# A depthwise convolution on TensorE in 32x32 blocks of the array, two channel groups side by side

## What was changed

Blocks of the array.

A group's Toeplitz matrix is zero except between equal channels. The change takes four channels of a group (32 rows) at a time: the matrix becomes 128 rows by 32 columns, four blocks, and each shift of a group four matmuls of 32 rows by 32 columns on tiles of the array. Two groups go side by side: the first on the diagonal tiles into bank 6, the second on tiles turned by one block into bank 7, so its rows come back by two transfers instead of one. A `conv(m)` now computes a pair; the first pair of a burst stands in the middle of its unit (before k tile 4), the second after it. Each pair waits until the pair before has been read. The counts of semaphores follow.

```diff
@@ -44,8 +44,9 @@
 
 
 
-PH, GC = 8, 16
+PH, GC, QC = 8, 16, 4
 NG = P // GC
+CONV_OUTS = NG + NG // 2
 REACH = 1 + (HIST + PH - 1) // PH
 HP = PH * (REACH - 1)
 PCOL = REACH - 1 + TP // PH
@@ -54,7 +55,6 @@
 YCOL = UCOL - (REACH - 1)
 NM = T // PH
 MN = NM // NT
-TOEP = REACH * P
 RING = 5
 BURST = 4
 FIRST_BURST = 3
@@ -232,11 +232,12 @@
         take = carve(high)
         hst = take(CT, NB, HP)
         take = carve(high[:, T:])
-        toep = take(RING, REACH, P)
+        toep = take(RING, REACH, QC * PH)
         take = carve(high[:, 5 * T:])
         shifted = take(CT * NG, REACH * PH)
         taps_rev = take(CT, CW)
-        same = take(GC)
+        same16 = take(GC)
+        same = take(QC)
         last_u = take(CT, HP)
         take = carve(mid)
         cos, sin, za, zs = take(T), take(T), take(T), take(T)
@@ -814,9 +815,10 @@
 
                 if n == 0:
                     pool.wait_ge(taps_in, 16 * PH)
+                    pool.wait_ge(pads, 2)
                 if n >= RING:
                     pool.wait_ge(conv_sum, n - RING + 1)
-                full = [P, REACH, GC, PH]
+                full = [P, REACH, QC, PH]
                 nc.gpsimd.tensor_tensor(
                     toep[:, n % RING, :, :].rearrange("p a (c f) -> p a c f", f=PH),
                     shifted[:, n, :].rearrange("p (a f) -> p a f", f=PH).unsqueeze(2).to_broadcast(full),
@@ -1140,21 +1142,24 @@
             token_sums(AX_R0, 0)
             unit(1, 2, 1, None)
 
-            def conv(n):
-
-                j, g = divmod(n, NG)
-                bank, at = 6 + n % BURST // 2, 256 * (n % 2)
-                if n == 0:
+            def conv(m):
+
+                j, g = divmod(2 * m, NG)
+                if m == 0:
                     pe.wait_ge(aux_read, AX_KROPE)
                 if g == 0:
                     pe.wait_ge(u_in[j], 16 * NG)
-                pe.wait_ge(toep_done, n + 1)
-                if n >= BURST:
-                    pe.wait_ge(conv_read, n // 2 - 1)
+                pe.wait_ge(toep_done, 2 * m + 2)
+                if m:
+                    pe.wait_ge(conv_read, m)
                 for a in range(REACH):
-                    r = mm(psum[:, bank, at:at + YCOL], toep[:, n % RING, REACH - 1 - a, :], uy[:, j % 2, g, a:a + YCOL],
-                           start=a == 0, stop=a == REACH - 1)
-                r.then_inc(conv_sum, 1)
+                    for d in range(2):
+                        for i in range(GC // QC):
+                            rows_, to = slice(32 * i, 32 * i + 32), 32 * ((i + d) % 4)
+                            r = mm(psum[to:to + 32, 6 + d, 0:YCOL], toep[rows_, (2 * m + d) % RING, REACH - 1 - a, :],
+                                   uy[rows_, j % 2, g + d, a:a + YCOL], start=a == 0, stop=a == REACH - 1,
+                                   tile_position=(32 * i, to), skip_group_check=True)
+                r.then_inc(conv_sum, 2)
 
             def rope(n, i, b, src):
 
@@ -1179,6 +1184,8 @@
                          13: {2: (AX_Q3, 0), 3: (AX_Q3, 1), 4: (AX_Q3, 2)}}.get(u, {})
 
                 def ready(k):
+                    if 0 <= u - FIRST_BURST < CT * NG // BURST and k == KT // 2:
+                        conv(2 * (u - FIRST_BURST))
                     if u == 11 and k == 1:
                         pe.wait_ge(conv_read, CT * NG // 2)
                     if k in turns:
@@ -1191,8 +1198,7 @@
                 unit(u % 2, u + 1, u, u - 1, beside(u))
                 b = u - FIRST_BURST
                 if 0 <= b < CT * NG // BURST:
-                    for n in range(BURST * b, BURST * (b + 1)):
-                        conv(n)
+                    conv(2 * b + 1)
                 for i in range(NT):
                     if u == 11:
                         ln_sums(i)
@@ -1844,7 +1850,9 @@
             dve.wait_ge(mats_in, 16)
             V.memset(shifted[:, :, :], 0.0)
             V.memset(hst[:, :, :, 0:HP - HIST], 0.0)
-            V.tensor_reduce(same, ident.rearrange("p (c f) -> p c f", f=PH), AX, ALU.add).then_inc(pads, 1)
+            V.tensor_reduce(same16, ident.rearrange("p (c f) -> p c f", f=PH), AX, ALU.add).then_inc(pads, 1)
+            dve.wait_ge(pads, 1)
+            V.tensor_reduce(same, same16.rearrange("p (i c) -> p c i", c=QC), AX, ALU.add).then_inc(pads, 1)
             for k in range(KT):
                 rest(0, k, k + 1)
                 add_squares(0, k)
@@ -2564,10 +2572,10 @@
                 act.wait_ge(evicted, 2 * j + 2)
                 A(zs, zs, ACT.Sigmoid).then_inc(sig_done, 1)
                 act.wait_ge(u_done, j + 1)
-                act.wait_ge(pads, 2)
+                act.wait_ge(pads, 3)
                 act.wait_ge(hist_set, CT)
                 if j >= 2:
-                    act.wait_ge(conv_in[j - 2], 16 * NG)
+                    act.wait_ge(conv_in[j - 2], 16 * CONV_OUTS)
                 for g in range(NG):
                     dma(uy[:, j % 2, g, :], ud[GC * g:GC * (g + 1), j, :, :]).then_inc(u_in[j], 16)
                 u = ud[:, j, :, :]
@@ -2583,7 +2591,7 @@
                 for m in range(BURST // 2 * b, BURST // 2 * (b + 1)):
                     j, g = divmod(2 * m, NG)
                     act.wait_ge(conv_sum, 2 * m + 2)
-                    src = psum[:, 6 + m % 2, :].rearrange("p (h n) -> p h n", h=2)
+                    src = psum[:, 6:8, 0:UCOL]
                     dst = uy[:, j % 2, g:g + 2, 0:NM]
                     A(dst[:, :, 0:TP // PH], src[:, :, 0:TP // PH], ACT.Copy)
                     A(dst[:, :, TP // PH:NM].rearrange("p h (b w) -> p h b w", b=NB),
@@ -2591,11 +2599,15 @@
                       ACT.Copy).then_inc(conv_read, 1)
                 if b % 2:
                     act.wait_ge(conv_read, BURST // 2 * (b + 1))
-                    for g in range(NG):
+                    for g in range(0, NG, 2):
                         dma(ud[GC * g:GC * (g + 1), j, :, 0:NM], uy[:, j % 2, g, 0:NM]).then_inc(conv_in[j], 16)
+                    for g in range(1, NG, 2):
+                        own, turned = GC * g, QC * PH
+                        dma(ud[own:own + 3 * QC, j, :, 0:NM], uy[turned:P, j % 2, g, 0:NM]).then_inc(conv_in[j], 16)
+                        dma(ud[own + 3 * QC:own + GC, j, :, 0:NM], uy[0:turned, j % 2, g, 0:NM]).then_inc(conv_in[j], 16)
 
             def conv_bias(j):
-                act.wait_ge(conv_in[j], 16 * NG)
+                act.wait_ge(conv_in[j], 16 * CONV_OUTS)
                 A(ud[:, j, :, 0:NM], ud[:, j, :, 0:NM], ACT.Identity, bias=cols[:, C_CB + j:C_CB + j + 1])\
                     .then_inc(bias_done, 1)
 
@@ -2710,7 +2722,7 @@
 
             def sample_in(h, b):
                 s = b % NCS
-                act.wait_ge(conv_in[s], 16 * CS_USES * h + (16 * (b // NCS) + 16 * NG))
+                act.wait_ge(conv_in[s], 16 * CS_USES * h + (16 * (b // NCS) + 16 * CONV_OUTS))
                 dma(csl[:, s, :], t["mem_in"][h, b]).then_inc(u_in[s], 16)
 
             def first_head_in():
@@ -2885,7 +2897,7 @@
             for k in OUTS:
                 dma(x[:, k, :], t["x_spill"][k]).then_inc(x_in[k], 16)
             for s in range(NCS):
-                act.wait_ge(conv_in[s], 16 * CS_USES * MH + 16 * NG)
+                act.wait_ge(conv_in[s], 16 * CS_USES * MH + 16 * CONV_OUTS)
             act.wait_ge(cp_out, 16 * MH + ONE)
             ffn(1, B_OUT1, AX_R3)
 
```

## The program it belongs to

```python
z = hn @ w_in
glu_a, glu_g = jnp.split(z[..., A_Q + 2 * A_KV:], 2, axis=-1)
u = glu_a * jax.nn.sigmoid(glu_g)
u_ext = jnp.concatenate([conv_hist.astype(u.dtype), u], axis=1)
c = jax.nn.silu(layernorm(causal_dwconv(u_ext, cw, cb), lng, lnb))
y = jnp.concatenate([o.reshape(bsz, t, A_Q), c], axis=-1) @ w_out

def causal_dwconv(u_ext, w, b):
    out = lax.conv_general_dilated(u_ext, w[:, None, :].astype(u_ext.dtype), window_strides=(1,),
                                   padding='VALID', dimension_numbers=('NWC', 'WIO', 'NWC'),
                                   feature_group_count=u_ext.shape[-1])
    return out + b.astype(out.dtype)
```

## The kernel as it stood

| | before |
|---|---|
| median of 3 runs | 2671.95 us (2671.38 to 2672.68) |
| profiled execution | 2667.71 us, span 2665.8 us |
| TensorE matmul busy | 2592.5 us (97% of the span) |
| VectorE, ScalarE, GpSimd busy | 65%, 36%, 57% |
| mean granted TensorE clock | 0.992 |
| TensorE's share of the chain that ended last | 83% |

### One profiled run, no edit

How to read it: one execution, slowest core, us unless ns; L and a number is a source line. 1 busy time by engine, 2 the same in 40 slices (tenths; PEclk the granted TensorE clock), 3 DMA queues, 4 the chain that set the end, 5 groups by cost and what they waited for, 6 DMA issues and landing times.

```text
span 2665.8 us, 44321 instructions
## 1 busy us (share of the span) xinstructions
PE 2592.5 (97%) x17441; PEld 2509.1 (94%) x17441; DVE 1729.4 (65%) x2301; ACT 957.2 (36%) x1830; POOL 1516.9 (57%) x1527
## 2 busy tenths in 40 slices
PE   7999999999999999999999999989999999999997
PEld 7998789999999999999989898978999999999997
DVE  5216955766668777787546464654776666877776
ACT  4112643433334443442413323142433333434334
POOL 6542523777778887862322321343476666888873
PEclk9999989999999999999999999999999999999998
DMA  6321021333346433432133241433133334644332
GB/s 197 68 60 42 2 106 50 133 148 146 141 150 236 143 140 136 147 119 67 37 108 34 76 85 56 97 115 127 58 141 141 142 141 163 227 138 147 136 131 93
DMA packets 162942, 308.23 MB, mean 116 GB/s; under 512 B 61756, under 2 KB 77116, under 8 KB 161968
## 3 DMA queue, kind: packets, MB, share of 16 engines
q1 hardware_dynamic: 87808, 243.19, 27.0%
q10 hardware_dynamic: 74656, 61.22, 7.9%
q0 software_dynamic: 272, 0.98, 0.1%
HBM read 204.18 MB, written 95.85 MB: 113 GB/s over the span
## 4 chain that ended last, share of the span: by engine, by line
PE 83%; DVE 8%; DMA 2%; issue 2%; ACT 2%; POOL 2%; ACTq 0%; SPq 0%; DVEq 0%; POOLq 0%
PE psum L1028 46%; PE psum L973 20%; PE psum L1392 5%; PE psum L1155 2%; PE psum L1434 1%; PE psum L1000 1%; PE psum L1468 1%; PE psum L1474 1%; PE psum L1424 1%; PE psum L1236 1%; DVE low L1796 1%; PE psum L1277 1%; DMA out_qk_s<-high 1%; DVE low L2135 1%; DVE a_lo L1635 1%
## 5 line engine op out<-in xcount | busy, mean ns | idle before, releaser
L763 POOL TENSOR_TENSOR w_lo<-w_raw,w_hi 128x256 fp32r<-128x256 f32 (+1 forms) x478 | 438.9, 930 | 243.1 <-ACT w_hi L2355 243.0
L1028 PE MATMUL psum<-a_hi,w_hi 128*128 128x288 f32 x2032 | 434.6, 295 | 2.4 <-DVE low L1796 1.3
L1028 PE MATMUL psum<-a_lo,w_hi 128*128 128x288 f32 x2032 | 433.2, 295 | 0.0
L1028 PE MATMUL psum<-a_hi,w_lo 128*128 128x288 f32 x2032 | 433.2, 295 | 0.0
L1796 DVE TENSOR_TENSOR low<-low,psum 128x576 f32<-128x576 f32 x441 | 330.5, 750 | 153.8 <-PE psum L1028 151.3
L2355 ACT ACTIVATE w_hi<-w_raw 128x256 fp32r<-128x256 f32 (+1 forms) x478 | 210.3, 456 | 528.5 <-POOL w_raw L777 356.7
L1028 PE MATMUL psum<-op_h,w_hi 128*128 128x288 f32 x2040 | 354.1, 296 | 6.7 <-DVE low L1796 6.4
L1028 PEld LDWEIGHTS psum<-a_hi,w_hi 128*128 128x128 f32 x2032 | 326.0, 188 | 4.4 <-DVE low L1796 2.9
L1028 PEld LDWEIGHTS psum<-a_hi,w_lo 128*128 128x128 f32 x2032 | 326.3, 188 | 0.0
L1028 PEld LDWEIGHTS psum<-a_lo,w_hi 128*128 128x128 f32 x2032 | 326.3, 188 | 0.0
L973 PE MATMUL psum<-a_hi,w_hi 128*128 128x384 f32 x1272 | 303.2, 346 | 23.2 <-DVE a_lo L1581 17.1
(11 more groups left out here) (316 smaller groups left out, 4628.6 us busy)
## 6 DMA issues: line engine op xcount, KB each, us to landing
w_raw<-in_wall SPq DMA_DIRECT2D x159, 512.0 KB, 4.6
ffn_rows<-low SPq DMA_DIRECT2D x224, 288.0 KB, 2.2
mid<-ffn_rows SPq DMA_DIRECT2D x50, 576.0 KB, 3.7
rbc<-ffn_rows SPq DMA_DIRECT2D x48, 576.0 KB, 3.7
mid<-in_wall SPq DMA_DIRECT2D x32, 512.0 KB, 4.6
low<-in_x ACTq DMA_DIRECT2D x16, 576.0 KB, 8.9
high<-in_mem_in ACTq DMA_DIRECT2D x32, 257.0 KB, 4.2
out_mem_s<-high ACTq DMA_DIRECT2D x32, 257.0 KB, 3.3
```

Of the source, the lines that this page charges most:

```text
L763: nc.gpsimd.tensor_tensor(w_lo_flat[:, at], src, w_hi_flat[:, at].bitcast(F32), ALU.subtract)\
L1028: r = mm(psum[:, bank + i, 0:QT], v[:, at.start + P * k:at.start + P * (k + 1)], rows(part, k)[:, qtok(i)], start=start and k == 0 and n == 0,
```

## A guess before measuring

The prediction took TensorE to bound the projection stage, with no gap in its chain. It summed 2672 - 12 (blocks) + 45 (waits) + 4 (clock) = 2709 us, range 2690 to 2742 us.

## Measured

The changed kernel takes 2696.49 us (median of 4 runs, 2695.41 to 2699.89) against 2672.31 us before.

The account below looks back on a forecast made before the run.

Parts of the forecast that it names:

- The wait: At the ends of units 3, 5 and 7 TensorE stands still about 15 us for ScalarE's read, three times: +45 us.
- The clock: If TensorE's clock falls in the pauses at the ends of units 3, 5 and 7, a few us more: +4 us.
- The blocks: Convolution bursts, eight 32x32 products for two full ones: about -12 us, between -24 us (eight together) and no gain (four).
- GpSimd's builds: Projection stage, 46.2 us busy: a quarter as wide, but nothing in TensorE's chain waits for them, so worth nothing.
- The rival: Convolution: reads come early enough to hide the three waits and eight blocks run together, 2648 us; chance of faster 0.04.

## Looking back

### Why the prediction was right about the loss, and where its sum was off

**The main cause.** The change lets only one pair of groups be in flight, so the second pair of the convolution, at the end of a unit, waits until ScalarE has read the first. The prediction said that TensorE would stand still for this three times, at the ends of units 3, 5 and 7, because that read stands behind ScalarE's spread step (which lays out the next channel tile), and the spread step needs the very unit that just ended. That is the cause: three waits of 14.1, 13.8 and 13.8 us, 41.6 us, and 5.6 us lost at the lower clock behind them. With ScalarE's order alone altered, so that it reads before it spreads, the changed kernel fell from 2696.5 to 2650.1 us; with the new places and waits alone, put on the old full products, the kernel before rose from 2673.7 to 2726.2 us. The loss does not need the blocks.

**The wait: about 45 us said, 41.6 us measured.** The parts of one wait had been read from the kernel before, 15.2 us, where they ran hidden behind the next burst and unit. Most of the difference is one part that shrank: the second piece of the gate product, 128 columns on VectorE. These are its lines (start, us, what) in the kernel before, in the changed kernel, and with the new waits on full products:

```profile
114.93 1.53 DVE L1864 TENSOR_TENSOR low<-mid 128x128 f32<-128x128 f32 x1
...
79.61 0.64 DVE L1872 TENSOR_TENSOR low<-mid 128x128 f32<-128x128 f32 x1
...
80.96 1.48 DVE L1867 TENSOR_TENSOR low<-mid 128x128 f32<-128x128 f32 x1
```

In the first and the third, GpSimd's builds are four times as wide and were running at that moment, and the waits of the third were longer by 0.8 us each. Four wide builds took 5.04 us with VectorE idle and 7.03 us beside this product. That VectorE and GpSimd slow each other is argued from these rows; no run took the builds away. The Trainium skill says in "GPSIMD Engine Reference", Specifications, that GpSimd shares its SBUF interfaces with VectorE and contends with it where VectorE has two inputs from SBUF, as this product has; by that, the trace agrees, with 1.53 us beside the wide builds and 0.64 us beside the narrow ones.

**The clock: 4 us said, 5.6 us measured.** It was the least founded term, since the kernel before has no pause of that kind in this stage, and that it came near is luck. The granted clock was 0.50 while the pair behind the wait ran, 3.19 us in place of 1.65.

**The blocks: -12 us said, about -18 us measured in the traces.** This is the term that was mis-sized most. The prediction weighed eight blocks that run together (-24 us) against four (no gain) and a limit on issuing small instructions, and took the half, which none of these gives. The eight do run together: with the two groups on the same tiles a pair took 3.12 us, with the second turned by a block 1.65 us. Sixteen pairs took 26.4 us in place of 47.8, less 21.4 us, and the half units behind them took 3.4 us of that back.

What keeps it from -24 is not the issue of instructions but the turn between whole and blocked products. The starts of the single passes in the traces show it. Inside a pair at the full clock, the eight passes of a round start 6 to 7 ns apart, and a new round begins every 149 ns, which is also the spacing of the full passes in the kernel before. The extra time lies at the two ends of a pair: 0.12 us on the way in (the first block starts 268 ns after the unit's last pass, where a full product started after 172, and the first round takes 173 ns in place of 148) and 0.24 us on the way back. That is 0.36 us per pair, 5.8 us in all, for which the prediction had no term. The Trainium skill says in "TensorEngine Tiling (Array Packing)", Key Properties, that changing the tiling mode drains TensorE; the trace agrees, with 0.36 us for the two changes around a pair, though no run shows that the drain is all of it. The Trainium skill's "TensorE: Matmul & The Clock Gate", Part 3, has small matmuls on different tiles run concurrently; the trace agrees for eight tiles, with 1.65 us against 3.12.

**GpSimd's builds: worth nothing by themselves, said and measured.** They fell from 46.2 to 19.4 us, and no idle time of TensorE in this stage ended on them in the kernel before or after. If the wide builds are what held the gate product up, the narrow ones did save some 0.8 us in each of the three waits, which the prediction did not see.

**The sum.** The waits came out 3.4 us shorter than said, the clock 1.6 us dearer and the blocks 6 us better: 2701 us in place of 2709. The measured median is another 5 us lower, by the short profiled execution of the kernel before (2667.7 us, its median 2672.3), from which the traces' differences are taken; no term of the prediction stands for that.

**The rival.** The way to the other side that had been named was 2648 us, if the reads came early enough to hide the waits and all eight blocks ran together. With the reads put early the kernel took 2650.1 us, 0.9912 of the kernel before (0.9894 to 0.9929). That it comes so near is in part chance: in the traces the convolution's stage got 18.2 us shorter, not 24, and the rest is those same 5 us. The waits that came with the blocks cost 47 us with their clock, more than twice what the blocks gave.

### What to carry to other kernels

When a product gets less room for its results (here two pairs of groups in flight became one), follow the engine that empties that room through its own order, not only its busy time: ScalarE was busy for 36% of the span, and still made TensorE wait for 42 us, as the read stood in its program behind a step that waited for TensorE. Look for such a circle wherever a wait is tightened from "the one before last" to "the last". And price an idle TensorE at more than the idle time: the first products behind each pause here ran at half the clock.

### What the runs showed of the hardware that was not expected

- 80 passes of 32 rows by 32 columns and 176 columns of data took 1.65 us on eight tiles, of which four at a time write to one PSUM bank on different partitions: 20.6 ns per pass. On four tiles they took 3.12 us, 39 ns per pass. On both, and with whole products of 128 x 128, a new round of passes began every 149 ns at the full clock; the eight passes of a round started within 47 ns.
- A change from whole products to blocks and back cost 0.36 us, 0.12 us on the way in and 0.24 us on the way back.
- VectorE's product over 128 columns took 1.50 to 1.53 us in the kernel before, 0.64 us in the changed one and 0.39 to 0.67 us where ScalarE read first; four builds of 160 columns on GpSimd took 1.69 us with VectorE idle and 4.06 us beside VectorE's products.
- The granted clock was 0.50 behind each of the three pauses of 14 us, and 1.00 again within the half unit that followed.
